# A hybrid DeltaNet and attention layer on eight cores: inversion levels on pairs of blocks, and the compression MLP from split weights

### What is the reference?

```python
# gated DeltaNet, 6 heads: inverse of a unit lower triangular matrix per chunk
a_mat = einsum('bhnid,bhnjd->bhnij', k_beta, k) * decay * (1.0 - eye)
t_mat = triangular_solve(eye + a_mat, eye, left_side=True, lower=True, unit_diagonal=True)
u = einsum('bhnij,bhnjd->bhnid', t_mat, v_beta)
...
# compression of the sparse attention's keys (i = 0) and values (i = 1), 31 blocks of 32 tokens
blocks = take(xs, blk_idx, axis=2) + cmp_pos[i]
hmid = gelu(einsum('bgcf,fh->bgch', blocks.reshape(B, G, n_cmp, CMP_LEN * hd), cmp_w1[i]))
return einsum('bgch,hd->bgcd', hmid, cmp_w2[i])
```

### What was edited?

For the five lower levels, two 128-blocks share one matmul: the stationary operand holds the odd columns of both, packed (`LT`, `TO`, `UO`), and the moving one has 128 columns (`YB`, whose parts off the diagonal stay zero). VectorE packs the odd columns (`pack_odd`), only these are transposed, and ScalarE copies the first product in two halves. In `levels_act` the splits (`pace`) now stand ahead of the side work of each level. Two broadcasts that VectorE wrote out are read as broadcasts by TensorE instead. The MLP's weights are split like all others; its blocks are split too, with high and low parts side by side in one stationary operand (`cb_hl`), so that a step is two matmuls; the two halves of the result are added in the transposition that follows, and the GELU comes after it.

```diff
-COST_KV, COST_OWN, COST_MLP = 0.655, 0.33, 0.435
+COST_KV, COST_OWN, COST_MLP = 0.655, 0.33, 0.23
-SPLIT = [unit for unit in STREAM if unit[0] != "mlp"]
+SPLIT, SPLIT_AT, N_SPLIT = STREAM, AT, len(STREAM)
...
 def project(pe, u, k, h_ready=None):
-                m = nc.tensor.matmul(mlp_bank(i), cb[:, i, l, :], raw[:, u % RAW, k * PAIR:(k + 1) * PAIR],
-                                     start=(l == 0), stop=(l == CMP_LEN - 1))
...
+                both = (mlp_bank(i), cb_hl[:, j % 2, l % CMP_STRIDE, :], w_hi[:, s, c])
+                high = (mlp_bank(i)[0:NC2, :], cb_hl[:, j % 2, l % CMP_STRIDE, 0:NC2], w_lo[:, s, c])
+                for x, (o, a, b) in enumerate((both, high) if l == 0 else (high, both)):
+                    m = nc.tensor.matmul(o, a, b, start=(l == 0 and x == 0), stop=(l == CMP_LEN - 1 and x == 1))
...
 def levels_pe(pe, h):
                 for lv in range(NL):
                     pe.wait_ge(t_v, NL * h + lv + 1)
-                    for c in blocks():
-                        m = nc.tensor.transpose(W[3][:, c], B["T"][:, c], ident)
-                    m.then_inc(tt_ps, 1)
...
+                    if lv < NL - 1:
+                        for c, d in pairs():
+                            m = nc.tensor.matmul(W[0][:, d], LT[:, lv, d], part(B["T"][:, c], lv, 0), start=True, stop=True)
...
+                    m.then_inc(y_ps, 1)
+                    if lv < NL - 1:
+                        pe.wait_ge(to_v, (NL - 1) * h + lv + 1)
+                        for _, d in pairs():
+                            m = nc.tensor.transpose(W[3][:, d], TO[:, d], ident)
+                        m.then_inc(tt_ps, 1)
...
                     fill(pe, ("dn", h, f"y{lv}"))
                     pe.wait_ge(u_a, NL * h + lv + 1)
-                    pe.wait_ge(y_a, NL * h + lv + 1)
-                    for c, d in zip(blocks(), halves()):
-                        if lv < NL - 1:
-                            m = nc.tensor.matmul(W[2][:, d], B["U"][:, c], YC[:, d], start=True, stop=True)
+                    pe.wait_ge(y_a, y_count(h, lv))
+                    if lv < NL - 1:
+                        for _, d in pairs():
+                            m = nc.tensor.matmul(W[2][:, d], UO[:, d], YB[:, d], start=True, stop=True)
...
 def levels_act(act, h):
+                    if lv < NL - 1:
+                        act.wait_ge(y_ps, NL * h + lv + 1)
+                        for r in (slice(0, P // 2), slice(P // 2, P)):
+                            nc.scalar.activation(paired(YB[r, :])[:, :, r], paired(W[0][r, 0:SEQ // 2])[:, :, r], ACT.Copy)\
+                                .then_inc(y_a, 1)
+                        act.wait_ge(tt_ps, NL * h + lv + 1)
+                        nc.scalar.activation(UO[:], W[3][:, 0:SEQ // 2], ACT.Copy).then_inc(u_a, 1)
...
+                    pace(f"d{lv}")
                     if lv == 0:
...
-                    pace(f"d{lv}")
...
+            def pack_odd(dve, h, lv):
+                dve.wait_ge(t_v, NL * h + lv + 1)
+                if lv == 0:
+                    dve.wait_ge(decay_a, 4 * h + 4)
+                nc.vector.tensor_copy(packed(TO[:], lv), part(B["T"][:], lv, 1)).then_inc(to_v, 1)
...
 def state_act(act, h, front):
+                    pace(f"s{i}" if i < TB - 1 else "v3")
                     if i < 2:
                         next(front, None)
-                    pace(f"s{i}" if i < TB - 1 else "v3")
```

More of the change, by code:

```diff
@@ L176, in quarters_by @@
 def quarters_by(key):
-    per = {"kv": 4, "own": 2}
-    return sum(1 for u, k in STEPS[:PLAN[key][1]] if STREAM[u][0] in per and k % per[STREAM[u][0]] == 0)
+    per = {"kv": 4, "own": 2, "mlp": 2}
+    return sum(1 for u, k in STEPS[:PLAN[key][1]] if k % per[STREAM[u][0]] == 0)
 def bc(ap, n):
@@ L313, in mlp_bank @@
         def mlp_bank(i):
-            return (X, W[0])[i][0:NC2, 0:CMP_HID]
+            return (X, W[0])[i][0:2 * NC2, 0:CMP_HID]
         def own_col(i):
@@ L348, in project @@
             s = q % RING
-            if kind == "kv":
+            if kind == "mlp":
+                i, l = n // 4, n % 4 * OWN_STEPS + k
+                j = n // 2
+                if k == 0 and n % 2 == 0:
+                    pe.wait_ge(cb_hi, j + 1)
+                    pe.wait_ge(cb_v, 3 * (j + 1))
+                if l == 0:
+                    pe.wait_ge(dil_o, DIL_H)
+                    pe.wait_ge(att_m, DIL_H)
+                c = slice(k % 2 * PAIR, (k % 2 + 1) * PAIR)
+                both = (mlp_bank(i), cb_hl[:, j % 2, l % CMP_STRIDE, :], w_hi[:, s, c])
+                high = (mlp_bank(i)[0:NC2, :], cb_hl[:, j % 2, l % CMP_STRIDE, 0:NC2], w_lo[:, s, c])
+                for x, (o, a, b) in enumerate((both, high) if l == 0 else (high, both)):
+                    m = nc.tensor.matmul(o, a, b, start=(l == 0 and x == 0), stop=(l == CMP_LEN - 1 and x == 1))
+            elif kind == "kv":
                 c = slice(k % 4 * P, (k % 4 + 1) * P)
@@ L571, in program @@
         with ExitStack() as c2, nc.Block() as block:
-            names = "kp vp kdec vb D A AT T U gb cr sk".split()
+            names = "kp vp kdec vb D A AT T U cr sk".split()
             B = {n: sb(c2, f"dn_{n}", [P, SEQ]) for n in names}
@@ L619, in part, with paired, pairs, y_count @@
                 return ap.rearrange("p (g t b) -> p g t b", t=2, b=LEVELS[lv])[:, :, odd, :]
+            def paired(ap):
+                return ap.rearrange("p (q n) -> p q n", q=TB // 2)
             def packed(ap, lv):
                 return ap.rearrange("p (g b) -> p g b", b=LEVELS[lv])
+            def pairs():
+                return [(slice(2 * p * P, 2 * (p + 1) * P), slice(p * P, (p + 1) * P)) for p in range(TB // 2)]
+            def y_count(h, lv):
+                return (2 * NL - 1) * h + min(2 * (lv + 1), 2 * NL - 1)
             def small_pe(pe):
@@ L708, in front_pe @@
                 k = kT[h % 2]
-                pe.wait_ge(rep_v, 2 * h + 1)
-                for c in blocks():
-                    m = nc.tensor.transpose(W[0][:, c], B["gb"][:, c], ident)
+                if h == 0:
+                    pe.wait_ge(g_ok, 2)
+                for b, c in enumerate(blocks()):
+                    m = nc.tensor.transpose(W[0][:, c], tok[:, h, C_GC, b:b + 1].to_broadcast([P, P]), ident)
                 m.then_inc(row_ps, 1)
@@ L720, in front_pe @@
                 yield
-                pe.wait_ge(rep_v, 2 * h + 2)
-                for c in blocks():
-                    m = nc.tensor.transpose(W[3][:, c], B["A"][:, c], ident)
+                pe.wait_ge(rn_v, h + 1)
+                for b, c in enumerate(blocks()):
+                    m = nc.tensor.transpose(W[3][:, c], rn[:, b:b + 1].to_broadcast([P, P]), ident)
                 m.then_inc(row_ps, 1)
@@ L734, in front_pe @@
                 pe.wait_ge(a_v, h + 1)
-                pe.wait_ge(decay_a, 3 * h + 3)
+                pe.wait_ge(decay_a, 4 * h + 3)
                 for c in blocks():
@@ L744, in levels_pe @@
                     pe.wait_ge(t_v, NL * h + lv + 1)
-                    for c in blocks():
-                        m = nc.tensor.transpose(W[3][:, c], B["T"][:, c], ident)
-                    m.then_inc(tt_ps, 1)
+                    if lv == NL - 1:
+                        for c in blocks():
+                            m = nc.tensor.transpose(W[3][:, c], B["T"][:, c], ident)
+                        m.then_inc(tt_ps, 1)
+                    pe.wait_ge(lt_v, NL * h + lv + 1)
+                    if lv == 0:
+                        pe.wait_ge(at_a, h + 1)
+                        pe.wait_ge(decay_a, 4 * h + 4)
+                    if lv < NL - 1:
+                        for c, d in pairs():
+                            m = nc.tensor.matmul(W[0][:, d], LT[:, lv, d], part(B["T"][:, c], lv, 0), start=True, stop=True)
+                    else:
+                        for c, d in zip(blocks(), halves()):
+                            m = nc.tensor.matmul(W[0][:, d], LL[:, c], part(B["T"][:, c], lv, 0), start=True, stop=True)
+                    m.then_inc(y_ps, 1)
[3 more added lines that the diff above has]
+                            m = nc.tensor.transpose(W[3][:, d], TO[:, d], ident)
+                        m.then_inc(tt_ps, 1)
                     if lv == 0:
@@ L771, in levels_pe @@
                     pe.wait_ge(u_a, NL * h + lv + 1)
-                    pe.wait_ge(y_a, NL * h + lv + 1)
-                    for c, d in zip(blocks(), halves()):
-                        if lv < NL - 1:
-                            m = nc.tensor.matmul(W[2][:, d], B["U"][:, c], YC[:, d], start=True, stop=True)
-                        else:
+                    pe.wait_ge(y_a, y_count(h, lv))
+                    if lv < NL - 1:
+                        for _, d in pairs():
+                            m = nc.tensor.matmul(W[2][:, d], UO[:, d], YB[:, d], start=True, stop=True)
+                    else:
+                        for c, d in zip(blocks(), halves()):
```

(62 more changed lines are left out.)

97 lines of the change are left out of this document (34 added, 63 removed).

### What does the profiler show before the change?

One profiled execution on the slowest core, in us unless ns is written; L12 is line 12 of the kernel. 1 busy time (PEld: TensorE's weight loads), 2 busy tenths in 40 slices (PEclk: granted clock), 3 DMA queues, 4 the chain that ended last, 5 costly groups with the idle time before them and its releaser, 6 DMA issues. The chain is left out here.

```text
span 1207.1 us, 13742 instructions; the slowest of 8 cores (1168.8 to 1207.1 us)
## 1 busy us (share of the span) xinstructions
PE 1110.7 (92%) x5363; PEld 805.6 (67%) x5363; DVE 771.2 (64%) x1151; ACT 611.8 (51%) x921; POOL 20.5 (2%) x22
## 2 busy tenths in 40 slices
PE   5998989999999799997999987999999899898996
PEld 4586878887877688886877754556555555555663
DVE  5677656565554434336311147889899898899995
ACT  6455454544533323233211125776676775767883
POOL 0104000000000000000000000000000000000000
PEclk9999999999899899998888878888889999997886
DMA  9372223222131323224332167999999999999994
GB/s 278 121 194 70 71 70 85 90 70 100 54 92 35 115 89 121 105 81 166 137 139 106 70 218 265 337 313 321 327 330 321 336 328 325 333 331 329 337 343 119
DMA packets 35591, 231.52 MB, mean 192 GB/s; under 512 B 4911, under 2 KB 5167, under 8 KB 8389
## 3 DMA queue, kind: packets, MB, share of 16 engines
q1 hardware_dynamic: 35527, 230.64, 57.6%
HBM read 230.08 MB, written 2.07 MB: 192 GB/s over the span
## 5 line engine op out<-in xcount | busy, mean ns | idle before, releaser
L1662 DVE TENSOR_TENSOR far_lo<-ffn_raw,far_hi 128x1024 fp32r<-128x1024 f32 x296 | 340.0, 1219 | 28.7 <-ACT far_hi L1656 28.6
L1656 ACT ACTIVATE far_hi<-ffn_raw 128x1024 fp32r<-128x1024 f32 x296 | 289.9, 1048 | 13.9 <-PE bank L1598 8.6
L1598 PE MATMUL bank<-far_hi,h_parts 128*66 128x512 f32 x704 | 237.3, 412 | 14.3 <-DVE far_lo L1662 14.3
L302 DVE TENSOR_TENSOR w_lo<-w_raw,w_hi 128x512 fp32r<-128x512 f32 x205 | 136.6, 704 | 152.8 <-ACT w_hi L296 152.4
L352 PE MATMUL bank<-h_hi,w_hi 128*128 128x512 f32 x512 | 218.1, 426 | 12.6 <-DVE w_lo L524 12.6
L352 PE MATMUL bank<-h_lo,w_hi 128*128 128x512 f32 x512 | 207.0, 404 | 0.0
L352 PE MATMUL bank<-h_hi,w_lo 128*128 128x512 f32 x512 | 206.3, 403 | 0.0
L296 ACT ACTIVATE w_hi<-w_raw 128x512 fp32r<-128x512 f32 x208 | 122.9, 626 | 130.6 <-PE bank L352 65.5
L1598 PEld LDWEIGHTS bank<-far_hi,h_parts 128*66 128x66 f32 x704 | 101.7, 144 | 87.3 <-DVE far_lo L1662 20.4
L1598 PE MATMUL bank<-far_lo,h_parts 128*66 128x512 f32 x352 | 144.3, 410 | 0.0
L352 PEld LDWEIGHTS bank<-h_hi,w_hi 128*128 128x128 f32 x512 | 101.1, 197 | 32.1 <-DVE w_lo L524 12.6
(11 more groups left out here) (298 smaller groups left out, 1242.6 us busy)
## 6 DMA issues: line engine op xcount, KB each, us to landing
ffn_raw<-in_ffn SPq DMA_DIRECT2D x148, 1024.0 KB, 9.1
w_raw<-in_weights SPq DMA_DIRECT2D x60, 1024.0 KB, 6.0
x_t<-in_x_t SPq DMA_DIRECT2D x3, 1024.0 KB, 12.1
w_raw<-in_weights SPq DMA_DIRECT2D x8, 256.0 KB, 11.4
bias_rows<-bias_row SPq DMA_DIRECT2D x10, 149.0 KB
bias_tab<-bias_rows SPq DMA_DIRECT2D x10, 132.0 KB
x_t<-in_x_t SPq DMA_DIRECT2D x2, 512.0 KB, 8.2
cst<-in_cst SPq DMA_DIRECT2D x1, 768.0 KB, 16.6
```

Of the source, the lines that this page charges most:

```text
L302: nc.vector.tensor_tensor(w_lo[:, q % RING, :], raw_quarter(q), w_hi[:, q % RING, :].bitcast(F32), ALU.subtract).then_inc(lo_done, 1)
L1598: m = nc.tensor.matmul(acc[0:NQ, :], x, w, start=(k == 0 and i == 0), stop=(k == n - 1 and i == 2))
L1656: nc.scalar.activation(f_hi[:, q % FRING, :], far_half(q), ACT.Copy).then_inc(far_hi_done, 1)
L1662: nc.vector.tensor_tensor(f_lo[:, q % FRING, :], far_half(q), f_hi[:, q % FRING, :].bitcast(F32), ALU.subtract)\
```

### How long did it take before?

| | before |
|---|---|
| median of 3 runs | 1207.83 us (1205.54 to 1209.55) |
| profiled execution, and its span on the slowest core | 1208.97 us, 1207.1 us |
| spans of the cores | 1168.8 to 1207.1 us |
| busy: TensorE, VectorE, ScalarE | 1110.7, 771.2, 611.8 us |
| DMA rate, mean over the span | 192 GB/s |
| four transposes of one level (head at 246 us) | 0.60 us |
| ScalarE, 260.16 us: table load ahead of the splits of weights | 1.28 us |

### Faster or slower?

Faster: a run takes 5.8% less time than it did.

The changed kernel took 0.942 of the time of the kernel before (95% interval 0.935 to 0.949), 1134.5 to 1142.9 us against 1205.4 to 1209.6, about 70 us less. The median of 1173.63 us over its first four executions cannot be read against that ratio without one fact: in two of them the four cores of one die ran at a mean clock of 0.81 to 0.86, the kernel took 1204.8 and 1204.4 us, and comparisons leave those out. On another chip (experiment 6) the same kernel took 0.953 (0.946 to 0.960), 1141.9 against 1195.4 us, 53.5 us less, with an interval from 48 to 64.

What follows compares the result with a forecast made beforehand. The prediction took TensorE to set the pace before about 700 us, with the feed-forward part after it streaming weights. It summed 33 (levels) + 8 (ScalarE) + 17 (MLP) - 13 = 45 us less, so about 1163 us, range 1145 to 1184.

Steps and rivals of the forecast that it cites:

- splits of weights ahead of ScalarE's side work: In the heads, splitting weights before ScalarE's table loads gives back 1 to 2 us a head, about 8 us.
- paired levels: In the inversion, fewer matmul records and transposes save 1.1 us a level, 33 us over the 30 paired levels.
- compression MLP, with its splits and blocks: In the MLP, 64 steps fall from 0.54 us to 0.28 at clock 0.81: 17 us less.
- longer lists of VectorE and ScalarE: Splitting MLP weights, preparing its blocks, and VectorE's convolution steps exposed in denser levels take 13 us off the gain.
- one gap in one window: At 262 to 266 us TensorE worked 2.57 of 4 us, while splits of weights stood behind table loads.
- in the inversion levels TensorE hardly pauses: Before about 700 us TensorE sets the pace, hardly pausing in the levels; 60.0 us busy of 60 around the MLP.
- Four records in place of eight save 1.1 us a level, and the chain of one level shrinks by about as much: In each level, records save about 0.45 us in each of two products, transposes 0.2; ScalarE's copies run beside TensorE.
- The packing of the odd columns: In the levels, VectorE's new packing stands under the first product; no time was charged for it.
- the MLP's blocks: VectorE and ScalarE now prepare them and split the MLP's weights: a cost, part of the 13 us taken off.
- the feed-forward part only slides forward: After about 700 us, weights stream at a DMA share of 0.93; this part only moves forward by the earlier saving.
- The rival named in the forecast: VectorE already bounds the levels, copies lengthen its queue, TensorE's clock falls after pauses: about 1215 us; chance of slower 0.04.

Runs made afterwards that it cites:

- experiment 6: The changed kernel again, nothing further changed, as a control on the third chip: 1141.9 against 1195.4 us for the kernel before, ratio 0.953 (0.946 to 0.960).

### Why was the prediction wrong?

The forecast was 1163 us, 45 us less than before. The kernel took about 1137 us, 70 us less, outside of the range of 1145 to 1184. By term:

| term | forecast, us less | measured, us less |
|---|---|---|
| splits of weights ahead of ScalarE's side work | 8 | 27 |
| paired levels | 33 | 11 (16 without the new order) |
| compression MLP, with its splits and blocks | 17 | 15.5 |
| longer lists of VectorE and ScalarE | -13 | contained in the two rows above |
| clock of the slowest cores on the first chip | no term | about 16 |

**The main cause of the gain is a chain that the forecast read as a side matter: ScalarE's splits of the projection weights stood behind SiLU, table load (1.28 us) and square root.** VectorE waited for the split, the level's subtraction stood behind VectorE's wait, and TensorE ran dry. The kernel before with nothing but the new order, splits first, took 1168.0 instead of 1194.9 us (ratio 0.9775, 0.974 to 0.981): a head fell from 55.4 to 50.0 us. With the old order put back in the changed kernel, a head rose from 47.8 to 52.2. The forecast gave the reorder 8 us in all, 1 to 2 us a head, from one gap in one window. The gap was read rightly, but "in the inversion levels TensorE hardly pauses" was not: it stood still for 3.5 us of a head of 55.1. In one head level 3 gave 2.1 us, level 4 1.1 us and the state and front parts 1.8 us. Part of this is clock: on core 3 TensorE stood still for 1.9 us in level 3, and the granted clock was 0.51 in the two microseconds after that; on core 5, where the clock held in the same place, level 4 took 3.99 us instead of 5.58. This term of the sum was mis-sized by a factor of more than three.

**"Four records in place of eight save 1.1 us a level, and the chain of one level shrinks by about as much" is the step that failed.** The price of TensorE's records was right (0.44 us of weight loads for the first product instead of 0.89), but only the first paired level of a head gave that price, 1.1 us. The four others gave 0.34, 0.45, 0.18 and 0.04 us. In them VectorE became the limit. In two of the four it has no pause at all between two subtractions, 3.23 and 3.50 us, and in all four the subtraction starts 0.3 to 0.9 us after the product that it takes has ended. The packing of the odd columns, which the forecast put under the first product at no cost, is 0.21 us of that list. ScalarE's copies, 0.57 and 0.38 us, also stand one behind the other now, where one used to run beside the product, so that TensorE waits about half a microsecond for them as well. Putting the removed TensorE work back outside the chain raised a head by 2.3 us only, from 47.8 to 50.1, for some 5.5 us of matmuls by the same prices; that is the 50.0 us of the unpaired kernel with the new order. Forecast for the pairing: 33 us, over six heads. Measured: 2.2 us a head on top of the new order, 3.1 without it, so 11 to 16 us over the five heads that gained. Head 0 gained nothing.

**The deduction of 13 us for VectorE's and ScalarE's longer lists named the right thing in the levels and missed its size; for the MLP's blocks it had the wrong sign.** That the denser levels would leave VectorE's convolution steps exposed is what the trace shows: a row of them, 2.3 us long, ends 0.28 us after the product. Those four levels fell 3.4 us a head short of their price of 4.4, 17 us over five heads, more than was taken off for all of this. The MLP's blocks, which the forecast counted as a burden, had cost more before: VectorE prepared them in one row of 7.6 us, and TensorE stood 6.3 us behind it and ran at a lower clock for 3 us after. Spread into four pieces, half of them in VectorE's idle time, they gave 6.8 us back. The splits of the MLP's weights did cost: they set the pace of its steps at 0.30 us where TensorE alone needs 0.23.

**The MLP's matmuls were priced at 17 us and gave 8.8**, for two reasons. 17 us were worked out at a clock of 0.81, where the 64 old steps took 0.54 us each and the new ones would take 0.28; at full clock it is 64 x (0.54 x 0.81 - 0.23) = 13 us. And VectorE's pace kept 4 of these. With the 6.8 us above the MLP gave 15.5 us as a whole, near the forecast by two errors that cancel. With the MLP alone the kernel took 1174.3 against 1195.4 us, an interval from 11 to 32 us less.

**The forecast that the feed-forward part only slides forward held**: its up-projections take 278.8 to 280.3 us before and after.

The stages add up to 5 x 7.6 + 15.5 = 53.5 us, and on another chip that was the difference of the medians (1141.9 against 1195.4 us). That alone would have given about 1154 us, inside the range, and it would have been luck: one term was 19 us too small and another 22 too large. **What carried the time out of the range is a term that the forecast did not have, the granted clock of the slowest cores: on the first chip about 16 us more were measured.** In the trace of before, core 3 was at 0.81 for most of 566 to 900 us and needed 316.8 us for the stretch between the heads and the last projection, where cores at full clock needed 298.8. It ended at 1207.1 us; core 5, with a mean clock of 0.976, ended at 1168.8. In the trace after, the slowest core lost 12.6 us in that stretch in the same way, and the spread of the cores fell from 38 to 21 us. Between the two traces the slowest cores differ by 66.0 us and the fastest by 48.4. Whether the change itself shortens the time at the lower clock on that chip, or its cores met it differently in that hour, no run settles: both kernels show it, on other cores and at other times.

The rival named in the forecast, VectorE as the limit of the levels, the kernel at a lower clock and 1215 us, was half right. VectorE did become the limit of four levels, but of shorter ones: its busy time in a head stayed at 33.1 us, the head shortened, and the clock held at 1.00.

### What carries over to other kernels?

When engines keep lists in a fixed order, look first at what stands in front of the item that another engine's chain needs: moving a split of 0.6 us ahead of a table load of 1.28 us brought more (27 us) than halving the matmuls of the same chain (11 to 16 us). Before pricing removed matmuls at full value, add up, level by level, what each other engine has in its list between two links of the chain: here VectorE had 3.2 to 3.5 us of work, and no level could become shorter than that. And a block of preparation that is charged to the engine "off the path" is free only in that engine's idle time: 7.6 us in one row stopped TensorE for 6.3; in four pieces, two of them elsewhere, for 2.7.

### What did the runs show of the hardware?

A lower clock of 0.81 can stay for long, and it takes some cores of a die or all of them. In the trace of before, the slices of 20 us of cores 2, 3, 6 and 7 show 0.81 without a break from 580 to 700 us, while core 4 had 1.00 in the same slices and TensorE was busy for 20.00 of 20 us on both sides from 600 to 660. The MLP's matmuls, which lie there, took 437 ns on cores 2, 3, 6 and 7 and 379 ns on cores 0, 1, 4 and 5: two cores of each die were slowed and two were not. From 760 to 880 us all four cores of the first die (0 to 3) show 0.81 and all four of the second 1.00. 0.81 lies between the two levels of 1.2 and 2.4 GHz.

The Trainium skill ("TensorE: Matmul & The Clock Gate", part 1) names a peak-current limiter that takes a whole die to 13/16, 81.2%, of the clock. The 0.81 agrees with it, and so do the first die from 760 us on and the execution of the changed kernel that took 1204.8 us, in which cores 0 to 3 had a mean clock of 0.807 to 0.813. The two cores of each die from 580 to 700 us do not, and there the measurement decides.

Short gaps can cost clock as well, but not each time. After the 1.9 us in which TensorE stood still in a level, the clock was 0.51 for the next two microseconds on core 3 of the kernel before and stayed at 1.00 on core 5. With TensorE dry from 561 to 567 us, core 4 of the kernel before had 0.70 in the window of 562 to 566 us and started its matmuls of 256 columns every 0.21 us until 570.4, then every 0.12. In the changed kernel core 7 kept 1.00 through a gap of 2.7 us, and in the heads, where TensorE waited for at most 0.9 us at a time, core 0 held 1.00 in every slice of 20 us from 120 to 360 us.
